# Memory attention in a two-block transformer kernel: both heads of a half in each visit of the tensor engine

### What is the reference?

```python
def memory_attention(q_raw, mem, mem_norm_g, w_mem_kv, qn_g, kn_g):
    q = rms_norm(q_raw.reshape(b, s, MEM_HEADS, MEM_HEAD_DIM), qn_g)
    k, v = jnp.split(rms_norm(mem, mem_norm_g) @ w_mem_kv, 2, axis=-1)
    k = rms_norm(k.reshape(b, m, MEM_HEADS, MEM_HEAD_DIM), kn_g)
    sc = jnp.einsum("bqhd,bmhd->bhqm", q, k) * (MEM_HEAD_DIM ** -0.5)
    p = jax.nn.softmax(sc, axis=-1)
    return jnp.einsum("bhqm,bmhd->bqhd", p, v).reshape(b, s, MEM_WIDTH)
...
o_mem = (mem_y * jax.nn.silu(mem_z)) @ w_mem_out[l]
```

### Which lines change?

Each of the five steps is done for both heads of a half in one visit, with 3, 3, 4, 3 and 3 granules ahead of the visits, where each head had its own visits (gaps 3, 2, 2, 1, 1, then 1 + 2, 2, 1, 1 for the second head, with the transposes of the output after the gaps of 1). The queries, the exponentials and the transposed probabilities get a second buffer. The arithmetic is the same.

```diff
+        MEM_BACK = 3, 3, 4, 3, 3
...
-                back(3)
-                for hh in range(2):
-                    h = 2 * h2 + hh
+                back(MEM_BACK[0])
+                heads = (2 * h2, 2 * h2 + 1)
+                for _ in heads:
                     unit(turn_pair)
-                    back(2)
...
+                back(MEM_BACK[1])
+                pe.wait_ge(unit_free, U.at())
+                for hh, h in enumerate(heads):
...
                     unit(fill)
-                    back(2)
...
-                    unit(fill)
-                    back(1)
...
+                back(MEM_BACK[2])
+                for hh in range(2):
+                    unit(lambda bk, s, hh=hh: turn_four(bk, mem_scores[hh]))
+                back(MEM_BACK[3])
...
                     unit(fill)
-                    back(1)
+                back(MEM_BACK[4])
+                for _ in heads:
                     unit(turn_pair)
-                    back(1 - hh)
...
@@ ScalarE
-                W.back(3)
+                W.back(MEM_BACK[0])
+                W.back(MEM_BACK[1])
                 for hh in range(2):
-                    W.back(2)
                     act.wait_ge(unit_done, W.U.at(1))
...
-                    W.back(2)
+                W.back(MEM_BACK[2])
+                for hh in range(2):
                     act.wait_ge(act_req, W.R.at(1))
...
-                    W.back(1)
-                    W.back(1)
-                    W.back(1 - hh)
-                    skip_units(3)
+                    skip_units(1)
+                W.back(MEM_BACK[3])
+                W.back(MEM_BACK[4])
+                skip_units(4)
+                for hh in range(2):
                     split_unit("B", 8 + 4 * h2 + 2 * hh)
                 W.back_end()
...
@@ VectorE
-                W.back(3)
+                W.back(MEM_BACK[0])
+                W.back(MEM_BACK[1])
...
+                W.back(MEM_BACK[2])
                 for hh in range(2):
...
+                for hh in range(2):
                     dve.wait_ge(unit_done, W.U.at(1))
-                    CP(mem_probs, W.bank()).then_inc(unit_free, 1)
+                    CP(mem_probs[hh], W.bank()).then_inc(unit_free, 1)
...
-                    W.back(1)
+                W.back(MEM_BACK[3])
+                for hh in range(2):
                     dve.wait_ge(unit_done, W.U.at(1))
...
-                    W.back(1)
-                    W.back(1 - hh)
+                W.back(MEM_BACK[4])
+                for hh in range(2):
                     low_part("B", 8 + 4 * h2 + 2 * hh)
                 W.back_end()
```

More of the change, by code:

```diff
@@ L327, in build @@
         memkT = work[:].rearrange("p (h k s) -> p h k s", h=EH, k=2)
-        mem_scores, mem_probs = area(38, 2), area(40, 2)
+        mem_scores, mem_probs = (area(38, 2), area(2, 2)), (area(40, 2), area(42, 2))
         memv = area(44, 8).rearrange("p (t n) -> p t n", t=T)
@@ L355, in build @@
         eq_squares = area(0, 4).rearrange("p (t n) -> p t n", t=T)
-        eqT = area(36, 2).rearrange("p (k s) -> p k s", k=2)
+        eqT = tuple(area(kb_, 2).rearrange("p (k s) -> p k s", k=2) for kb_ in (36, 0))
         grow_first, grow = arena[0:GAINS[0][1], 0:P], arena[0:NG - GAINS[0][1], P:2 * P]
@@ L838, in _, with fill @@
                 background("ge", "ge")
-                back(3)
-                for hh in range(2):
-                    h = 2 * h2 + hh
+                back(MEM_BACK[0])
+                heads = (2 * h2, 2 * h2 + 1)
+                for _ in heads:
                     unit(turn_pair)
-                    back(2)
-                    def fill(bk, s, h=h):
+                back(MEM_BACK[1])
+                pe.wait_ge(unit_free, U.at())
+                for hh, h in enumerate(heads):
+                    def fill(bk, s, h=h, hh=hh):
                         for t in range(T):
                             for k in range(2):
-                                last = mm(bk[:, t * 256:(t + 1) * 256], eqT[:, k, t * P:(t + 1) * P], memkT[:, (h + 2) % EH, k, :],
+                                last = mm(bk[:, t * 256:(t + 1) * 256], eqT[hh][:, k, t * P:(t + 1) * P], memkT[:, (h + 2) % EH, k, :],
                                           start=(k == 0), stop=(k == 1))
                         return last
-                    pe.wait_ge(unit_free, U.at())
                     unit(fill)
-                    back(2)
[L855 to L858, removed]
-                    unit(fill)
-                    back(1)
-                    def fill(bk, s, h=h):
+                back(MEM_BACK[2])
+                for hh in range(2):
+                    unit(lambda bk, s, hh=hh: turn_four(bk, mem_scores[hh]))
+                back(MEM_BACK[3])
+                for hh, h in enumerate(heads):
+                    def fill(bk, s, h=h, hh=hh):
                         for t in range(T):
                             for k in range(2):
-                                last = mm(bk[:, t * 256:(t + 1) * 256], mem_probs[:, (2 * t + k) * P:(2 * t + k + 1) * P],
+                                last = mm(bk[:, t * 256:(t + 1) * 256], mem_probs[hh][:, (2 * t + k) * P:(2 * t + k + 1) * P],
                                           memv[:, k, h * ED:(h + 1) * ED], start=(k == 0), stop=(k == 1))
@@ L1393, in _ @@
                         g = GCOL["mem_qn_g_2"] + k
-                        ins = act.activation(eqT[:, k, :], W.bank()[:, k * S:(k + 1) * S], ACT.Copy, scale=gcol[:, g:g + 1])
+                        ins = act.activation(eqT[hh][:, k, :], W.bank()[:, k * S:(k + 1) * S], ACT.Copy, scale=gcol[:, g:g + 1])
                     ins.then_inc(unit_free, 1)
                     skip_units(1)
-                    W.back(2)
+                W.back(MEM_BACK[2])
+                for hh in range(2):
                     act.wait_ge(act_req, W.R.at(1))
                     for t in range(T):
-                        o = slice(t * 256, (t + 1) * 256)
-                        ins = act.activation(mem_scores[:, o], W.bank()[:, o], ACT.Exp, scale=float(ED) ** -0.5,
-                                             bias=sm[:, 16 + t:17 + t], accum_out=sm[:, 24 + t:25 + t])
+                        o, k = slice(t * 256, (t + 1) * 256), 2 * hh + t
+                        ins = act.activation(mem_scores[hh][:, o], W.bank()[:, o], ACT.Exp, scale=float(ED) ** -0.5,
+                                             bias=sm[:, 16 + k:17 + k], accum_out=sm[:, 24 + k:25 + k])
                     ins.then_inc(act_done, 1)
                     W.R.next()
-                    W.back(1)
-                    W.back(1)
-                    W.back(1 - hh)
-                    skip_units(3)
+                    skip_units(1)
[3 more added lines that the diff above has]
+                for hh in range(2):
                     split_unit("B", 8 + 4 * h2 + 2 * hh)
@@ L2311, in _ @@
                 for hh in range(2):
-                    ins = TT(stage[:, W.U.slot(4, 5 * hh), :].rearrange("p (t n) -> p t n", t=T), a[:, :, hh * ED:(hh + 1) * ED],
+                    ins = TT(stage[:, W.U.slot(4, hh), :].rearrange("p (t n) -> p t n", t=T), a[:, :, hh * ED:(hh + 1) * ED],
                              four[1][:, :, hh:hh + 1].to_broadcast([P, T, ED]), ALU.mult)
@@ L2319, in _ @@
                         dve.wait_ge(acc_free[W.C.slot(2, -1)], W.C.rounds(2, 1))
+                dve.sem_inc(unit_src, 1)
+                SRC.n += 1
                 W.background(2)
-                W.back(3)
-                for hh in range(2):
[L2323 to L2332, removed]
+                W.back(MEM_BACK[0])
+                W.back(MEM_BACK[1])
+                dve.sem_inc(unit_src, 2)
+                SRC.n += 2
+                W.U.next(2)
+                W.back(MEM_BACK[2])
+                for hh in range(2):
+                    dve.wait_ge(unit_done, W.U.at(1 + hh))
+                    most = sm[:, 16 + 2 * hh:18 + 2 * hh]
+                    dve.tensor_reduce(most, W.bank(hh).rearrange("p (t k) -> p t k", t=T), AX.X, ALU.max, negate=True).then_inc(step, 1)
                     dve.wait_ge(step, V.next())
-                    TS(sm[:, 16:18], sm[:, 16:18], float(ED) ** -0.5, None, ALU.mult).then_inc(act_req, 1)
+                    TS(most, most, float(ED) ** -0.5, None, ALU.mult).then_inc(act_req, 1)
                     dve.wait_ge(act_req, REQ.next())
+                for hh in range(2):
                     dve.wait_ge(act_done, W.R.next())
@@ L2340, in _ @@
                     SRC.n += 1
[L2341 to L2344, removed]
+                dve.reciprocal(sm[:, 24:28], sm[:, 24:28]).then_inc(step, 1)
+                dve.wait_ge(step, V.next())
+                both = sm[:, 24:28].rearrange("p (h t) -> p h t", h=2)
+                TT(both, both, r_two.unsqueeze(1).to_broadcast([P, 2, T]), ALU.mult).then_inc(step, 1)
+                dve.wait_ge(step, V.next())
+                for hh in range(2):
                     dve.wait_ge(unit_done, W.U.at(1))
```

(11 more changed lines are left out.)

### What did one profiled run look like?

The page is one execution under the profiler, slowest core; times in us unless marked ns, Lnnn a source line. Parts: engine busy times, 40 slices in busy tenths (PEclk is TensorE's granted clock), DMA queues, the critical chain, the costliest instruction groups (busy, mean ns, idle before and its releaser), DMA issues. The chain is left out here.

```text
span 2529.1 us, 30472 instructions
## 1 busy us (share of the span) xinstructions
PE 2516.6 (100%) x11622; PEld 2077.8 (82%) x11622; DVE 1544.9 (61%) x2115; ACT 1134.6 (45%) x1441; POOL 0.2 (0%) x4
## 2 busy tenths in 40 slices
PE   9999999999999999999999999999999999999999
PEld 7777778888888888888888888888888888888887
DVE  6666664466556555557556765567557757664554
ACT  5444434444444444443545454444435555544443
POOL 0000000000000000000000000000000000000000
PEclk9999999999999999999999999999999999999999
DMA  9655456666666666655656555565665455456554
GB/s 269 209 170 159 135 165 193 190 214 191 190 182 188 184 191 191 189 186 188 194 194 204 186 181 175 166 185 186 190 188 175 156 171 177 155 182 183 186 190 135
DMA packets 234786, 464.20 MB, mean 184 GB/s; under 512 B 19290, under 2 KB 26112, under 8 KB 234272
## 3 DMA queue, kind: packets, MB, share of 16 engines
q1 hardware_dynamic: 233440, 458.37, 58.1%
q10 hardware_dynamic: 1216, 4.07, 0.5%
HBM read 459.90 MB, written 2.49 MB: 183 GB/s over the span
## 5 line engine op out<-in xcount | busy, mean ns | idle before, releaser
L1529 DVE TENSOR_TENSOR w_lo<-raw,w_hi 128x1024 fp32r<-128x1024 f32 x864 | 1040.7, 1219 | 797.7 <-ACT w_hi L1117 778.9
L1117 ACT ACTIVATE w_hi<-raw 128x1024 fp32r<-128x1024 f32 x864 | 905.2, 1056 | 1132.3 <-PE acc L485 1022.9
L483 PE MATMUL acc<-w_hi,x_hi_A 128*128 128x512 f32 x1880 | 744.1, 396 | 1.6 <-DVE w_lo L1529 1.6
L485 PE MATMUL acc<-w_hi,x_lo_A 128*128 128x512 f32 x1880 | 732.8, 390 | 0.0
L484 PE MATMUL acc<-w_lo,x_hi_A 128*128 128x512 f32 x1880 | 732.0, 389 | 0.0
L483 PE MATMUL acc<-w_hi,x_hi_B 128*128 128x512 f32 (+1 forms) x1216 | 473.2, 389 | 0.0
L485 PE MATMUL acc<-w_hi,x_lo_B 128*128 128x512 f32 (+1 forms) x1216 | 470.2, 387 | 0.0
L484 PE MATMUL acc<-w_lo,x_hi_B 128*128 128x512 f32 (+1 forms) x1216 | 469.8, 386 | 0.0
L483 PEld LDWEIGHTS acc<-w_hi,x_hi_A 128*128 128x128 f32 x1880 | 353.1, 188 | 84.1 <-issue 11.3
L485 PEld LDWEIGHTS acc<-w_hi,x_lo_A 128*128 128x128 f32 x1880 | 352.9, 188 | 74.7
L484 PEld LDWEIGHTS acc<-w_lo,x_hi_A 128*128 128x128 f32 x1880 | 353.3, 188 | 71.0 <-issue 0.5
(11 more groups left out here) (268 smaller groups left out, 1279.8 us busy)
## 6 DMA issues: line engine op xcount, KB each, us to landing
raw<-in_w_in_dram SPq DMA_DIRECT2D x376, 512.0 KB, 4.0
raw<-in_w_ffn_gate_dram SPq DMA_DIRECT2D x88, 512.0 KB, 4.1
raw<-in_w_ffn_up_dram SPq DMA_DIRECT2D x88, 512.0 KB, 4.4
raw<-in_w_ffn_down_dram SPq DMA_DIRECT2D x88, 512.0 KB, 4.6
raw<-in_w_out_dram SPq DMA_DIRECT2D x32, 512.0 KB, 4.5
raw<-in_w_mem_kv_dram SPq DMA_DIRECT2D x32, 512.0 KB, 4.8
raw<-in_w_mla_out_dram SPq DMA_DIRECT2D x32, 512.0 KB, 4.7
raw<-in_w_o_dram SPq DMA_DIRECT2D x32, 512.0 KB, 4.8
```

The source lines that it names most:

```text
L483: mm(o, xh, hi[:, k, :], start=(kt == first_k), stop=False)
L485: last = mm(o, xl, hi[:, k, :], start=False, stop=(kt == (last_k or c.kts) - 1))
L1117: ins = act.activation(w_hi[:, s, 0:n], raw[:, r, 0:n], ACT.Copy)
L1529: ins = dve.tensor_tensor(w_lo[:, s, 0:n], raw[:, r, 0:n], w_hi32[:, s, 0:n], ALU.subtract)
```

### How long did it take before?

| what | value |
|---|---|
| time, median of 3 (range) | 2531.77 us (2530.76 to 2532.56) |
| the profiled execution: time, span | 2530.93 us, 2529.1 us |
| busy: TensorE, VectorE, ScalarE | 2516.6, 1544.9, 1134.6 us |
| share of the DMA queue q1 in 16 engines' span | 58.1% |
| VectorE, low halves (L1529): count, mean | 864, 1219 ns |
| ScalarE, high halves (L1117): count, mean | 864, 1056 ns |
| the halves of the memory attention, first and last units | 1501.8 to 1644.0 us |

### What happened to the run time?

The kernel now needs 0.6% more time.

The changed kernel takes 2547.64 us (median of six executions, 2541.62 to 2548.57) against 2531.62 us before: the ratio is 1.006 with a 95% interval of 1.0049 to 1.0071, 16.0 us slower. Five of the six executions lie between 2547.2 and 2548.6 us with a mean granted clock of 0.997; the sixth took 2541.62 us with 0.999.

A forecast was written before the change was run, and what follows sets the result against it. The prediction took the tensor engine to bound the kernel; waits of 2 x 5.6 = 11.2 us less 0.5 us for merged visits gave +10.7 us, so 2542.5 us, range 2538 to 2546.5.

The forecast's parts named there:

- the thinner lead of split weights: Only four split granules fit; after a gap of k granules, 4-k are ready behind the visit, where formerly 2 or 3 were.
- TensorE bounds the kernel and never waited there: Before the change the tensor engine is busy 80.00 of 80 us, with weight granules split ahead of it.
- the transposes of the exponentials, with nothing split behind them, cost 2.8 us: Gap of 4: next granule ready near 3.65 us, eight transposes end near 0.85; wait 2.8 us in each half.
- the last visit of a half, with one granule behind it, costs 2.8 us: Tensor engine covered to 3.6 us, next split granule ready near 6.4 us; wait 2.8 us in each half.
- the products of probabilities and values keep enough ready: Products keep one granule against about 5.9 us of work, covered until 6.2 us: no wait.
- 2 or 3 granules were ready behind every visit formerly: Before the change, 2 or 3 split granules of 2.72 us each stood ready behind a visit.
- merging saves 0.5 us: Visits fall from 20 to 10; each merged pair was given 0.05 us, 0.5 us in all.
- an added wait of the tensor engine lengthens the kernel one for one: Because the tensor engine is always busy, each us it waits was taken to add one us to the kernel.
- 11.2 - 0.5 = 10.7 us: Two halves with 5.6 us of waits each, 11.2, less 0.5 for merged visits: 10.7 us slower.

### Why was the prediction wrong: it had the waits right and what follows them at nothing?

The main cause of the measured 16.0 us is the thinner lead of split weights: with the same merged visits, but gaps of 4, 4, 3, 3 and 2 granules (blocks of 128 x 1024 weights) ahead of them in place of 3, 3, 4, 3 and 3, the kernel took 2531.07 us against 2531.3 before. Of the 16.0 us, 10.2 are listed as waits of TensorE for the low half of the weights, four in the trace, and most of the rest is TensorE's clock at its lower level right after those waits: with the waits filled for the most part by added products, and the next granule as late as in the changed kernel, the kernel took 2542.26 us, 10.8 above before, and no lower clock followed.

- That TensorE bounds the kernel and never waited there: right. It was busy 80.00 of 80 us before, and the trace before lists no wait from 1480 to 1700 us.
- That the transposes of the exponentials, with nothing split behind them, cost 2.8 us: right, the trace lists 2.64 us in both halves, and from start to start the next granule came 2.9 us later than in the kernel without the wait. The steps were as forecast: the first copy 0.71 us after the visit's start, the second at 1.55, the low half from 2.40 to 3.6.
- That the last visit of a half, with one granule behind it, costs 2.8 us: right, 2.49 and 2.46 us listed. The wait stood behind the two high parts, the gate's two tanh and one rounding on ScalarE.
- That the products of probabilities and values keep enough ready: right, no wait is listed there. (That 2 or 3 granules were ready behind every visit formerly is not exact: behind the gap of 3 at the start of a half there was one.)
- That merging saves 0.5 us: not shown. With the waits taken away the kernel was 0.2 us faster than before, and the interval of that ratio (0.9989 to 1.0009) holds 1.
- That "an added wait of the tensor engine lengthens the kernel one for one": this step failed. It led to 11.2 - 0.5 = 10.7 us and 2542.5 us, and put what follows a wait at nothing. A wait of 2.5 us can be followed by some eight matmuls that start 0.43 us apart where 0.23 us is normal, because the granted clock falls to half; the granule took 4.44 us against 2.72, or against 2.86 behind a wait without the fall. All four waits of the profiled execution had this, about 1.6 us each. The time of 2547.64 us fell above the range of 2538 to 2546.5 us, whose sum had no term for it. With the clock held up by added products the excess was 10.8 us, next to the 10.7 forecast: the sum gives the price of the waits alone.

The scatter goes with the clock. One of six executions took 2541.62 us, near the forecast, with a mean clock of 0.999 where the others had 0.997. With only the transposes left short of split weights, one execution had its two waits of 2.6 us without a fall of the clock behind them and took 2536.34 us, 5.0 above before; others of that kernel took up to 2540.4, that one with a mean clock of 0.998 where the rest had 0.999.

The Trainium skill, "TensorE: Matmul & The Clock Gate", section "HAM oscillation — how this bites in real kernels", tells of a like shape: waits of some 3 to 5 us for DMA between groups of matmuls, after which each group starts at the low clock. The traces here agree in the fall behind a wait, but show it after shorter ones, of 2.46 to 2.64 us, and not after every one.

### What carries over to other kernels?

Merging visits to a bounding engine lengthens the gap ahead of each visit, and where an engine that feeds it must empty the visit in program order, the buffers filled ahead are used up by that longer gap: count what stands ready behind each visit (here 4 - k granules of 2.72 us) against the time that the feeding engines need to empty it and refill. Put the long gaps ahead of visits that nobody on the feeding engines waits for before going on, and the short ones ahead of those that they must empty first; here that alone gave back the 16 us. And price a wait of TensorE with what follows it: the four waits of 2.5 to 2.6 us, with the low clock behind each, cost 17.1 us in the trace, 4.3 us each.

### What did the runs show of the hardware that was not expected?

- Waits of TensorE of 2.46 to 2.65 us were followed, more often than not, by a fall of the granted clock to its lower level for some eight matmuls of 512 columns, 1.6 us in all. The fall did not come at one set point: in the first place of the changed kernel 0.4 us after the engine had gone on, in another kernel 1.3 us after it. It did not come each time: four of four in the profiled execution of the changed kernel, one of two and none of two in the kernels with half of the waits. What decides it in one execution was not found out. Waits of 0.30 to 0.48 us, with products of constants ahead of them, were followed by no fall.
- A fall needs no wait of that length ahead of it. In four of the seven profiled executions the clock also stood at 0.50 from 282 to 284.5 us, far ahead of the memory attention; before it TensorE had waited 0.25 us and then spent 1.95 us on sixteen matmuls two columns wide. In the other three, with the same matmuls ahead, it stayed at 1.00. So a mean clock of 0.999 for an execution does not say where it fell.
- A product of two float32 operands, 256 columns wide, is listed as two matmuls of 0.21 us spacing, so it costs 0.43 us; 11 of them were 22 rows and 4.7 us.
